# Spreading the third attention pattern of each next head pair over the second half of the pair in front

**Profile.** How to read it: one execution, slowest core, us unless ns; L and a number is a source line. 1 busy time by engine, 2 the same in 40 slices (tenths; PEclk the granted TensorE clock), 3 DMA queues, 4 the chain that set the end, 5 groups by cost and what they waited for, 6 DMA issues and landing times.

```text
span 2241.3 us, 32719 instructions; the slowest of 8 cores (2232.8 to 2241.3 us)
## 1 busy us (share of the span) xinstructions
PE 2081.4 (93%) x11296; PEld 1023.9 (46%) x11296; DVE 1126.8 (50%) x1647; ACT 947.0 (42%) x1527; POOL 186.7 (8%) x201
## 2 busy tenths in 40 slices
PE   5888879899999999999989887898999999999998
PEld 1555534344444444444446564343444444444443
DVE  3677877555421221125855787765654112211376
ACT  4688886544311001113656888854523110011232
POOL 4110000000110000000130100000000100010000
PEclk9999999999999999999999999999999999999999
DMA  8752432474644203531253524253535721062113
GB/s 230 134 69 48 74 57 45 69 132 57 94 57 62 38 1 47 71 39 29 83 127 86 67 56 80 32 94 57 113 49 83 96 34 26 1 89 29 30 34 135
DMA packets 240187, 154.43 MB, mean 69 GB/s; under 512 B 88795, under 2 KB 217979, under 8 KB 239995
## 3 DMA queue, kind: packets, MB, share of 16 engines
q0 software_dynamic: 152240, 85.01, 29.1%
q1 hardware_dynamic: 87788, 67.33, 10.3%
HBM read 211.07 MB, written 21.00 MB: 104 GB/s over the span
## 4 chain that ended last, share of the span: by engine, by line
PE 83%; ACT 7%; issue 4%; DVE 4%; DMA 2%; ACTq 0%; DVEq 0%; POOL 0%; SPq 0%; POOLq 0%
PE ps L116 67%; PE ps L113 15%; ACT YP L113 2%; DVE X L113 2%; ACT G L113 2%; ACT scr L113 2%; DMA ring<-w_in 1%; DVE YP L113 1%; DVE hT L113 1%; ACT sq L113 1%; ACT hT L113 0%; ACT L113 0%; DMA X<-kst 0%; DVE scr L113 0%; ACTq L90 0%
## 5 line engine op out<-in xcount | busy, mean ns | idle before, releaser
L116 PE MATMUL ps<-hT,ring 128*128 128x512 bf16 x4536 | 1116.9, 382 | 13.6 <-DMA ring<-w_in 8.1
L116 PEld LDWEIGHTS ps<-hT,ring 128*128 128x128 bf16 x4536 | 443.1, 99 | 509.1 <-issue 28.3
L113 ACT ACTIVATE scr<-ps 128x512 f32<-128x512 f32 x480 | 274.7, 596 | 894.4 <-PE ps L113 871.7
L113 ACT ACTIVATE YP<-ps 128x512 bf16<-128x512 f32 x504 | 291.6, 592 | 158.5 <-PE ps L113 148.9
L113 DVE TENSOR_TENSOR G<-ps,scr 128x512 bf16<-128x512 f32 x176 | 113.4, 686 | 465.3 <-PE ps L113 465.3
L116 PE MATMUL ps<-G,YP 128*128 128x512 bf16 x1280 | 297.2, 379 | 0.0
L113 DVE TENSOR_TENSOR X<-ps,X 128x512 f32<-128x512 f32 x192 | 131.1, 688 | 177.8 <-PE ps L113 177.6
L113 PE MATMUL ps<-hT,ring 128*128 128x512 bf16 x648 | 218.2, 381 | 0.1
L113 DVE TENSOR_TENSOR YP<-YP,Ebuf 128x1024 bf16<-128x1024 bf16 x252 | 173.1, 688 | 84.3 <-ACT YP L113 83.3
L116 PEld LDWEIGHTS ps<-G,YP 128*128 128x128 bf16 x1280 | 125.3, 98 | 151.0
L113 PE MATMUL ps<-YP,G 128*128 128x512 bf16 (+2 forms) x536 | 159.5, 301 | 6.3 <-DVE X L113 3.5
(11 more groups left out here) (82 smaller groups left out, 1813.6 us busy)
## 6 DMA issues: line engine op xcount, KB each, us to landing
ring<-w_in POOLq DMA_DIRECT2D x42, 512.0 KB, 8.1
X<-x SPq DMA_DIRECT2D x16, 1024.0 KB, 13.8
YP<-w_ffn_down POOLq DMA_DIRECT2D x8, 1408.0 KB, 18.5
ring<-w_ffn_gate POOLq DMA_DIRECT2D x20, 512.0 KB, 6.2
ring<-w_ffn_up POOLq DMA_DIRECT2D x20, 512.0 KB, 7.9
ring<-w_out POOLq DMA_DIRECT2D x8, 1024.0 KB, 9.6
xscr<-X SPq DMA_DIRECT2D x8, 1024.0 KB, 4.2
X<-xscr SPq DMA_DIRECT2D x8, 1024.0 KB, 8.6
```

Of the source, the lines that this page charges most:

```text
L113: self.prog[eng].append(lambda e, c=call, s=s: getattr(e, c[0])(*c[1], **c[2]).then_inc(s, 1))
L116: self.prog[eng].append(lambda e, c=call: getattr(e, c[0])(*c[1], **c[2]))
```

**Starting point.**

| | us |
|---|---|
| time, median of 3 runs | 2242.9 (2240.28 to 2244.51) |
| time of the profiled execution | 2242.86 |
| its span, slowest core (all cores 2232.8 to 2241.3) | 2241.3 |
| TensorE matmul busy | 2081.4 (93%) |
| VectorE busy | 1126.8 (50%) |
| ScalarE busy | 947.0 (42%) |

**Reference program.**

```python
DILATED_PATTERNS = ((128, 1), (512, 4), (2048, 16))   # (window, dilation)

h = rmsnorm(x, norm_mix_g[l])
proj = jnp.einsum('bsd,de->bse', h, w_in[l])
qa, ka, va, qb, kb, vb, ga, gb = jnp.split(proj, split_points, axis=-1)
qa = rmsnorm(qa.reshape(B_, S_, 8, 64), qnorm_a_g[l])
ka = rmsnorm(ka.reshape(B_, S_, 8, 64), knorm_a_g[l])
...
def dilated_mixer(q, k, v, biases):
    outs, lses = [], []
    for (w, d), bias in zip(DILATED_PATTERNS, biases):
        half = w // (2 * d)
        ...                       # positions regrouped by residue mod d
        o, lse = banded_attention(to_sub(q), to_sub(k), to_sub(v), bias, half, half)
        outs.append(...); lses.append(...)
    wts = jax.nn.softmax(jnp.stack(lses, axis=0), axis=0)
    return jnp.einsum('pbsh,pbshd->bshd', wts, jnp.stack(outs, axis=0))
...
merged = sigmoid(ga) * (ya @ w_branch_a[l]) + sigmoid(gb) * (yb @ w_branch_b[l])
x = x + merged @ w_out[l]        # then SwiGLU, then the per-layer input embedding
```

**Modification.** The third-pattern steps of pair c+1 no longer stand at its start, but by twos behind each of the last four groups of pair c; pair 0 keeps its eight at the start. The projections no longer come in one segment per pair with a drain between them, but in five parts that end at steps 28, 68, 108, 134 and 160. Within them the q and k units go by token chunk, so that a chunk of a buffer is overwritten after its last use in the pair before. `Fill.force` runs dense work until a condition holds: all q and k of the pair before its first third-pattern step, all V units before V is loaded for pair 2. `counted` and `last_use` only count and assert while the program is built.

```diff
--- before.py
+++ after.py
@@ -422,6 +422,12 @@
                     fn()
                 if not self.q:
                     self.credit = 0.0
+
+            def force(self, cond):
+                while not cond():
+                    c, fn = self.q.popleft()
+                    self.credit -= c
+                    fn()
 
             def drain(self):
                 while self.q:
@@ -530,6 +536,20 @@
             if pend is not None:
                 out.append(pend)
             return out
+
+        cnt = collections.Counter()
+
+        last_use = {}
+
+        def counted(unit, key, region=None):
+            mms, (cost, fin) = unit
+
+            def f():
+                if region:
+                    assert now[0] >= last_use.get((key, region), 0), (key, region, now[0], last_use[(key, region)])
+                fin()
+                cnt[key] += 1
+            return mms, (cost, f)
 
         def q_unit(l, key, wcol, width, c, n, banks, stat):
             return qk_unit(l, key, wcol, width, n, 24, q_dst(c % 2, n), banks, stat)
@@ -693,10 +713,12 @@
             return h * EW + off, [[0, rep], [1, width]]
 
         def pair_steps(l, c, fin_hook):
+
             buf = c % 2
             pb, acc = c % 2, accs[c % 2]
             KALL = [("k", buf, n) for n in range(NTC)] + [("kp", buf)]
             steps = []
+            third, groups = steps, []
             dq = {}
 
             def q_rd(u, ns):
@@ -730,6 +752,8 @@
                 for u in range(2):
                     h = 2 * c + u
                     g = {}
+                    steps = []
+                    groups.append(steps)
                     qv = qv_[buf]
                     qo = 512 * Q
 
@@ -804,7 +828,7 @@
                             late_add(6, fin)
                             fin_hook(Q)
                     g["post"] = post
-            return steps
+            return third, groups
 
         def b_steps(l, fill_of, pre_of, batch_of):
             steps = []
@@ -1147,46 +1171,77 @@
             sbank = lambda: 7
             kq = [kb_unit(l, n, dbank, sbank) for n in range(NTC)] + [vb_unit(l, t, dbank) for t in range(4)]
             qbu = {(cc, n): qb_unit(l, cc, n, dbank, sbank) for cc in range(4) for n in range(NTC)}
-            segs = []
-            u1_ = [k_unit(l, ("A", l, 1), 128, 512, 1, n, dbank, sbank) for n in range(NTC)]
-            u1_ += [q_unit(l, ("A", l, 1), 0, 512, 1, n, dbank, sbank) for n in range(NTC)]
-            vu = [v_unit(l, ("A", l, 1), 1, tp, dbank) for tp in range(8)]
-            s0 = []
-            for a_, b_ in zip(u1_, vu):
-                s0 += [a_, b_]
-            segs.append(weave(s0) + [(0.0, lambda l=l: wdone(("A", l, 1)))])
-            for c in (2, 3):
-                s_ = [k_unit(l, ("A2", l), 256 + (c - 2) * 128, 512, c, n, dbank, sbank) for n in range(NTC)]
-                for n in range(NTC):
-                    s_.append(q_unit(l, ("A2", l), (c - 2) * 128, 512, c, n, dbank, sbank))
-                    s_.append(kq[(c - 2) * 4 + n])
-                fin_ = [(0.0, lambda l=l: (wdone(("A2", l)), wdone(("KVB", l))))] if c == 3 else []
-                segs.append(weave(s_) + fin_)
+            def done(l, c):
+                return lambda: cnt[("qk", l, c)] == 8
+
+            def qks(c, key, base):
+                ks = [counted(k_unit(l, key, base[1], 512, c, n, dbank, sbank), ("qk", l, c), ("k", c % 2, n)) for n in range(NTC)]
+                qs = [counted(q_unit(l, key, base[0], 512, c, n, dbank, sbank), ("qk", l, c), ("q", c % 2, n)) for n in range(NTC)]
+                return ks, qs
+
+            k1_, q1_ = qks(1, ("A", l, 1), (0, 128))
+            k2_, q2_ = qks(2, ("A2", l), (0, 256))
+            k3_, q3_ = qks(3, ("A2", l), (128, 384))
+            vu = [counted(v_unit(l, ("A", l, 1), 1, tp, dbank), ("v", l)) for tp in range(8)]
+            sB = [q2_[0], vu[0], vu[1], k2_[0], vu[2], vu[3], q2_[1], vu[4],
+                  k2_[1], vu[5], q2_[2], vu[6], k2_[2], vu[7], k2_[3], q2_[3]]
+            sC = [kq[4], q3_[0], kq[5], k3_[0], kq[6], q3_[1], k3_[1], kq[7], q3_[2], k3_[2], k3_[3], q3_[3]]
+
             def free_acc():
-                late_flush()
+                fill_state["free"]()
                 S.alias(K_X3, K_ACC[0])
+            fill_state = {"free": late_flush}
             w3 = weave([qbu[(cc, n)] for n in (0, 1) for cc in range(4)])
-            segs.append(w3[:8] + [(0.0, free_acc)] + w3[8:])
+            parts = [(28, weave(k1_ + q1_)),
+                     (68, weave(sB) + [(0.0, lambda l=l: wdone(("A", l, 1)))]),
+                     (108, weave(sC) + [(0.0, lambda l=l: wdone(("A2", l)))]),
+                     (134, weave(kq[0:4]) + [(0.0, lambda l=l: wdone(("KVB", l)))]),
+                     (160, w3[:8] + [(0.0, free_acc)] + w3[8:])]
             fill = Fill()
-            steps = []
+            pairs = []
+
+            def hook_of(c):
+                def hook(part):
+                    if c == 3:
+                        return
+                    if part == "p3":
+                        if c != 1:
+                            vt_loads(c + 1, part)
+                        return
+                    if c == 1:
+                        fill.force(lambda: cnt[("v", l)] == 8)
+                    vt_loads(c + 1, part)
+                return hook
             for c in range(4):
-                def hook(part, c=c):
-                    if c < 3:
-                        vt_loads(c + 1, part)
-                ps_ = pair_steps(l, c, hook)
-                tot = sum(x_[0] for x_ in segs[c])
-                for st in ps_:
-                    st["fill"] = (tot - 4.0) / 35.0 if c == 0 else tot / 37.0
-                if c == 0:
-                    ps_[1]["fill"] = ps_[2]["fill"] = 2.5
-                for st in ps_:
-                    pass
-
-                def pre(c=c):
-                    fill.drain()
-                    fill.add(segs[c])
-                ps_[0]["pre"] = pre
-                steps += ps_
+                pairs.append(pair_steps(l, c, hook_of(c)))
+            steps = list(pairs[0][0])
+            for c in range(4):
+                for gi, g_ in enumerate(pairs[c][1]):
+                    steps += g_
+                    if c < 3 and gi >= 4:
+                        two = pairs[c + 1][0][2 * (gi - 4):2 * (gi - 4) + 2]
+                        if gi == 4:
+                            two[0]["pre"] = lambda c=c: fill.force(done(l, c + 1))
+                        steps += two
+
+            def late_v():
+                fill.force(lambda: cnt[("v", l)] == 8)
+                vt_loads(2, "p3")
+            pairs[1][1][3][0]["pre"] = late_v
+            where = {id(st): i for i, st in enumerate(steps)}
+            for c in range(2):
+                for st in pairs[c][0] + [st for g_ in pairs[c][1] for st in g_]:
+                    for q in st["qk"]:
+                        for k_ in q[4]:
+                            kk = (("qk", l, c + 2), k_)
+                            last_use[kk] = max(last_use.get(kk, 0), where[id(st)])
+            at = 0
+            for end, items in parts:
+                tot = sum(x_[0] for x_ in items)
+                for i in range(at, end):
+                    steps[i]["fill"] = tot / (end - at - 3)
+                at = end
+            steps[0]["pre"] = lambda: [fill.add(items) for _, items in parts]
             run_steps(steps, fill, 4)
             fill.drain()
 
```

**Outcome.** Change in run time: +2.0%.

The changed kernel took 2287.09 us (median, lowest 2285.65) against 2243.36 us for the kernel before on the same chip: a ratio of 1.0197, with a 95% interval of 1.0179 to 1.0214. It is 44 us slower; 14 us less had been forecast.

A forecast was written before the change was run, and what follows sets the result against it. ScalarE was taken as the bound, giving at most some 30 us per layer. Of 12.2 us idling and about 8 us low clock per layer, about 7 us was expected back, 14 us in two layers: 2229 us, range 2208 to 2246.

The forecast's parts named there:

- VectorE's copies hold TensorE up; spreading them smooths the seams and gives 7 us per layer: Dilated branch's pair starts: attend matmuls wait for VectorE's copies and additions; smoothing three inner seams gives about 7 us per layer.
- the dip of 248:256 us: One of the slices at the pair starts where TensorE's busy time drops and low granted clock withholds time.
- No work is removed, the order alone changes: Projection units, score steps and copies keep their number across the stage; only their order changes.
- the 12.2 us of idling: Idle TensorE in a layer's four pair-start slices: 3.2 + 3.2 + 2.3 + 3.5 us.
- the 8 us of low clock: Low granted clock in 152:160, 184:200 and 248:256 withholds about 8 us more.
- Forced projections and K and V transfers become stalls of 2 to 4 us each, 2250 us: Ahead of steps 28, 68 and 108, early projections and transfers stall 2 to 4 us each; 2250 us; slower 0.15.
- the other side: Strongest way to a slower kernel: stalls ahead of steps 28, 68 and 108, making 2250 us; slower 0.15.
- The sum that gave 2229 us: Three inner seams smoothed, part of the time becoming ScalarE's limit: about 7 us per layer, 14 us in two layers.

**Why the prediction was wrong.**

**The main cause.** The change was slower by 44 us because it brings TensorE to inputs that have only just been asked for. TensorE takes its matmuls in order, so each late input stops scores, attends and projections together, and a stretch of low granted clock often follows (0.80 in 184:192 us, behind 5.2 us of waiting for K). On the slowest core TensorE's idle time grew by 23.3 us and its busy time, for the same 11,296 matmuls, by 19.5 us, while the mean granted clock fell from 0.985 to 0.977. The shares were measured with the median span of die 0's four cores, 2238.6 us before and 2280.5 us after. With only the step order put back it was 2266.4 us. So 28 us come from the projection schedule that the change needed, and 14 us from the spreading itself. With three costs removed (the reloads of V left out, the dense work at the stage's start put back, the statistics matmuls covered) it was 2261.1 us with the steps spread and 2246.6 us with them put back. So with the steps put back the three held about 20 us of the schedule's 28, and the spreading again costs 14.5 us. The times of the slowest core say the same: with the order alone put back the kernel took 1.23% more than before (1.01 to 1.44), against 1.97% for the whole change.

**"VectorE's copies hold TensorE up; spreading them smooths the seams and gives 7 us per layer": this was the step that failed.** Copies did end most of the waits. Of the 14.2 us that attend matmuls of the first layer waited for copies and additions in the kernel before, 12.3 us (11 of 13 waits) ended with a copy. With the same projection schedule, spreading the steps lowered these waits only from 16.9 to 15.0 us in a layer (median of the cores), and from 17.1 to 13.7 us with the three costs removed. The part that ended with copies fell from 13.3 to 8.0 us, and the part that ended with additions rose from 3.6 to 7.0. So the gain was 2 to 3 us per layer, and against the kernel before nothing of it was left (14.2 and 15.0 us). One reason can be seen. Two multiplications that end a query chunk come as a block of about 2.3 us ahead of a copy or an addition, in either order. These are lines of VectorE's timeline in the changed kernel, and the attend matmul that was waiting:

```profile
258.69 2.27 DVE L113 TENSOR_TENSOR YP<-X,G 64x512 bf16<-64x512 f32 x2 [1.55 <-ACT G L113]
260.99 0.69 DVE L113 COPY X<-ps 128x512 f32<-128x512 f32 x1
```

```profile
261.94 0.27 PE L116 MATMUL ps<-YP,G 128*128 128x128 bf16 x2 [3.58 <-DVE X L113]
```

The longest wait of the kernel before, in the dip of 248:256 us, is the same:

```profile
248.86 2.34 DVE L113 TENSOR_TENSOR YP<-X,G 64x512 bf16<-64x512 f32 x2 [1.55 <-ACT G L113]
251.23 0.69 DVE L113 COPY X<-ps 128x512 f32<-128x512 f32 x1
```

```profile
252.07 0.48 PE L116 MATMUL ps<-YP,G 128*128 128x128 bf16 x3 [3.54 <-DVE X L113]
```

The copy itself lasts 0.69 us of the 3.54 or 3.58 us waited. Before it stand the multiplications, and before them VectorE had waited 1.55 us for ScalarE's exponential of the denominators. An average by form (copies of 684 ns, eight in a row) did not say what filled the waits; the timeline around one wait would have.

**"No work is removed, the order alone changes": right.** Busy time of VectorE and ScalarE moved by under 2 us. But the 12.2 us of idling and the 8 us of low clock per layer in four slices of 8 us were counted as what could be won, and it was not asked what each slice was waiting for. In the one at 184:192 us TensorE waited 2.3 us for a square and 0.9 us for an exponential, both ahead of the next pair's first step, and for no copy.

**"Forced projections and K and V transfers become stalls of 2 to 4 us each, 2250 us": the right mechanism, kept as the other side and sized too small.** The sum that gave 2229 us held no term for it. Its own figure is small too: six such stalls (three deadlines in each of two layers) are 12 to 24 us, while 2250 us is 7 us above the kernel before. Four forms of it could be read and tried:

- K at its deadline. In the changed kernel TensorE waited 5.2 us at step 68 of the first layer's 160 (2.1 to 5.9 us over the cores) for the last K chunk, whose transfer was issued behind four V loads; one issue lasted 5.72 us. With the third-pattern steps put back, and so 12 steps more before that chunk is read, no core waited for it. Without the V reloads, steps spread, the two K transfers issued in 1.37 us and that wait was gone as well; die 0 took 15 us less (one execution, and a kernel with fewer transfers).
- V at the start. The old kernel did 5 us of dense work in steps 1 and 2 while the first V tiles came. The change dropped it, and the second layer's first wait for V went from 0 to 3.2 us to 3.5 to 7.9 us. With that work alone put back it was 2.1 us at most, and the ratio fell from 1.0197 to 1.0136, some 14 us; by die 0 it was 10 us.
- Squares. Where a part of the projection list ends, a statistics matmul stands directly behind its own unit and waits for ScalarE: 13.9 us in the first layer against 5.1. Moving these matmuls gave 7 us by the ratios, with overlapping intervals, and 10 us by die 0; adding four such places per layer to the kernel before cost 0.33% (0.20 to 0.45). The wait is real, but a small part.
- q right before its use. This wait shows only where the squares are covered. Then the spread pair's first scores wait 2.7 to 3.0 us for the last q write; in the changed kernel itself TensorE had stood 2.9 us for the square just ahead, and no core waits for q.

These do not add up. The V reloads, the start and the squares removed together gave about 21 us, where the single runs (15, 14 and 7) promised 36, since TensorE reaches the next deadline earlier and waits there: with the squares' places covered, the wait for K grew from 2.1 to 5.9 us to 4.5 to 8.2 us.

**The clock was left out of the loss.** The prediction counted low clock as something to be won back, and gave its stalls no price beyond their length. Here is one uncovered square, in TensorE's timeline:

```profile
112.45 0.38 PE L113 MATMUL ps<-hT,ring 128*128 128x512 bf16 x1
115.70 0.58 PE L113 MATMUL ps<-sq,cst_b 128*128 128x512 bf16 x1 [2.87 <-ACT sq L113]
116.07 0.42 PE L116 MATMUL ps<-YP,G 128*128 128x128 bf16 x2
```

After 2.87 us of idling the same 512 columns show 0.58 us instead of 0.38. The clock behaves alike around the wait for K: TensorE was busy for 2.8 of 8 us in 176:184, and the granted clock was 0.80 in 184:192. The Trainium skill, "TensorE: Matmul & The Clock Gate" (section "What's actually happening"), says that the array's clock is passed in full or in part according to how busy the engine has lately been; the trace agrees in kind. None of the matmuls behind the waiting one started before it. That agrees with what the Trainium skill says on the same page under "Step-by-step: what each phase is for": the matmuls stay in program order, and only weight loads are pulled ahead.

**What stays open.** The place of the V units in the projection list was tried and made little or no difference (ratio 1.0132 with them in the first pair, 1.0136 without; 5 us by die 0). With the old order of steps and the first 40 steps as before, 0.91% (0.75 to 1.07) remain, so most of the schedule's cost lies in the later pairs. How it divides there between the chunk order and the forced completion was not tried apart. With the three costs removed and the steps put back die 0 took 2246.6 us, 8 us above the kernel before, although that run leaves out V reloads which the kernel before has; for that rest no cause is shown. How much the left-out reloads give by their smaller traffic alone was not tried either.

**What to carry to other kernels.**

Before steps are interleaved, list for each of them what it reads and how many steps lie between that input's last producer and its first use. A step taken from behind a boundary brings its deadline along, and the slack that it loses can cost more than the engine balance it gives (here 14 us against waits for VectorE shorter by 2 to 3 us per layer). In a kernel bound by an in-order TensorE, count a wait as its length and the low clock behind it (here 23.3 us of idling came with 19.5 us of slower matmuls), and look up in the timeline what ended each wait before balancing averages.

**What the runs showed of the hardware.**

A K transfer's issue on SyncE lasts 0.58 us in the median of this stage; one lasted 5.72 us behind four gathering V loads, and so held the K transfer for which TensorE was waiting. A wait can also be moved by removing another: with the squares covered, the wait for K was 4.5 to 8.2 us over the cores instead of 2.1 to 5.9 us, and a wait of 3.0 us for q appeared. Cores of one chip differ in their mean granted clock for the same program: 0.977 to 0.982 in the changed kernel, 0.985 to 0.990 in the one before.
